# The inner norms' inverse roots kept in PSUM, and the first half's products taken as six and two

## What was changed

In the two inner norms (`st` 1 and 2) the last step of `newton` writes the inverse root into the half's PSUM bank in place of `RB`, the products read it there, and the bank is freed after the half's last product. The products of the first half come as 0 to 5 and 6 to 7, each group ahead of the addition of the squares that they followed, in place of 0 to 2, 3 to 5 and 6 to 7 behind three additions. The other norms are as before.

```diff
-    def newton(key, inv, y, tmp, v, at=slice(0, T)):
+    def newton(key, inv, y, tmp, v, at=slice(0, T), stays=False):
...
-        B.free(key, root_["v", key])
+        if not stays:
+            B.free(key, root_["v", key])
...
-        e.scalar_tensor_tensor(out=y, in0=tmp, scalar=1.5, in1=y, op0=ALU.add, op1=ALU.mult).then_inc(*root_.hit(("y", key)))
+        e.scalar_tensor_tensor(out=B[key][:, at] if stays else y, in0=tmp, scalar=1.5, in1=y, op0=ALU.add,
+                               op1=ALU.mult).then_inc(*root_.hit(("y", key)))
...
-                e.tensor_tensor(k.slot(j)[:, at], k.slot(j)[:, at], k.RB[:, at], ALU.mult).then_inc(
+                e.tensor_tensor(k.slot(j)[:, at], k.slot(j)[:, at], B["norm", st, half][:, at], ALU.mult).then_inc(
                     *hl.hit(("prod", st, j, half)))
+                if j == 7:
+                    B.free(("norm", st, half), hl["prod", st, 7, half])
...
-        newton(("norm", st, half), 1.0 / D, k.RB[:, :], k.slot(8), k.slot(9), HALF[half])
+        newton(("norm", st, half), 1.0 / D, k.RB[:, :], k.slot(8), k.slot(9), HALF[half], st in (1, 2))
...
             tile(m, half)
+            if half == 1 and m < 6:
+                products(st, 0, range((0, 6)[m - 4], (6, 8)[m - 4]))
             add_half(st, m, half)
             if (m, half) == (7, 0):
                 root_half(st, 0)
-            if half == 1 and m < 7:
-                products(st, 0, range((0, 3, 6)[m - 4], (3, 6, 8)[m - 4]))
```

## The computation

```python
def first_block(x, c, ...):
    h = rmsnorm(x, norm1_g) * (1.0 + sc1) + sh1
    mix = mixers(h @ w_in) @ w_out
    x = x + g1 * mix
    h2 = rmsnorm(x, norm2_g) * (1.0 + sc2) + sh2          # inner norm 1
    return x + g2 * conv_gated_ffn(h2, w_up, conv_w, conv_b, w_down)

def second_block(x, c_2, ...):
    h = rmsnorm_2(x, g_pre_mix) * (1.0 + sc1) + sh1       # inner norm 2
    proj = h @ w_in_2
    ...

def rmsnorm(x, g):
    return x * lax.rsqrt(jnp.mean(x * x, axis=-1, keepdims=True) + EPS) * g
```

## The kernel as it stood

| what | value |
|---|---|
| median of three runs | 1471.36 us (1471.25 to 1472.13) |
| the profiled execution, its own time | 1473.32 us |
| its span | 1471.5 us |
| granted TensorE clock over the span | 0.978 |
| TensorE busy | 1410.8 us (96%) |
| VectorE busy | 835.4 us (57%) |
| ScalarE busy | 655.6 us (45%) |
| GpSimd busy | 705.8 us (48%) |
| chain that ended last | TensorE 83%, VectorE 8%, ScalarE 4%, GpSimd 2% |

### One profiled run, no edit

One profiled execution on the slowest core, in us unless ns is written; L12 is line 12 of the kernel. 1 busy time (PEld: TensorE's weight loads), 2 busy tenths in 40 slices (PEclk: granted clock), 3 DMA queues, 4 the chain that ended last, 5 costly groups with the idle time before them and its releaser, 6 DMA issues.

```text
span 1471.5 us, 18686 instructions
## 1 busy us (share of the span) xinstructions
PE 1410.8 (96%) x7447; PEld 1190.4 (81%) x7447; DVE 835.4 (57%) x1300; ACT 655.6 (45%) x1202; POOL 705.8 (48%) x377
## 2 busy tenths in 40 slices
PE   6889989999999999899999999999999999999997
PEld 6668779888888888887778877888888888888886
DVE  5567746678888675646777976553366321312125
ACT  5355536443431341534766765456454332323232
POOL 1337554455545454543333454338806655646440
PEclk7899999999999999989999999999999999999998
DMA  9515532356565464421122321114211232232311
GB/s 337 143 40 171 178 110 87 115 200 200 172 200 200 159 213 136 136 59 58 54 62 58 86 58 58 58 58 144 91 53 58 86 115 86 88 113 86 114 58 58
DMA packets 141767, 167.62 MB, mean 114 GB/s; under 512 B 14192, under 2 KB 125424, under 8 KB 141680
## 3 DMA queue, kind: packets, MB, share of 16 engines
q1 hardware_dynamic: 141680, 166.42, 35.2%
HBM read 164.31 MB, written 2.10 MB: 113 GB/s over the span
## 4 chain that ended last, share of the span: by engine, by line
PE 83%; DVE 8%; ACT 4%; POOL 2%; issue 1%; DMA 1%; SPq 0%; DVEq 0%; ACTq 0%
PE B L550 80%; PE B L972 1%; POOL WL L2237 1%; ACT WH L1156 1%; PE B L782 1%; DVE SC L1730 1%; DVE ZF L1806 1%; DVE SC L2123 1%; DVE ZF L2098 1%; PE B L665 1%; DMA SC<-in_w_ada 1%; DVE SC L1895 0%; DVE SC L1714 0%; POOL G L2275 0%; DVE M L2096 0%
## 5 line engine op out<-in xcount | busy, mean ns | idle before, releaser
L2237 POOL TENSOR_TENSOR WL<-RAW,WH 128x512 fp32r<-128x512 f32 (+1 forms) x196 | 478.2, 2453 | 523.3 <-ACT WH L1156 479.2
L550 PE MATMUL B<-HH,WH 128*128 128x512 f32 (+2 forms) x1040 | 404.6, 392 | 5.8 <-ACT HH L1242 2.1
L550 PE MATMUL B<-HH,WL 128*128 128x512 f32 (+2 forms) x1040 | 397.9, 385 | 0.0
L550 PE MATMUL B<-HL,WH 128*128 128x512 f32 (+2 forms) x1040 | 386.7, 384 | 0.0
L550 PE MATMUL B<-ZR,WH 128*128 128x512 f32 (+1 forms) x1200 | 325.9, 359 | 0.1
L1156 ACT ACTIVATE WH<-RAW 128x512 fp32r<-128x512 f32 (+1 forms) x196 | 195.3, 1026 | 195.6 <-PE B L550 185.7
L550 PEld LDWEIGHTS B<-ZR,WH 128*128 128x128 f32 x1200 | 214.3, 189 | 33.5 <-POOL WL L2237 0.3
L550 PEld LDWEIGHTS B<-HH,WH 128*128 128x128 f32 x1040 | 197.1, 190 | 46.1 <-issue 4.1
L550 PEld LDWEIGHTS B<-HH,WL 128*128 128x128 f32 x1040 | 196.8, 189 | 39.1
L550 PEld LDWEIGHTS B<-HL,WH 128*128 128x128 f32 x1040 | 192.4, 189 | 34.6
L550 PE MATMUL B<-ZR,WL 128*128 128x512 f32 (+1 forms) x600 | 214.8, 358 | 0.0
(11 more groups left out here) (229 smaller groups left out, 1645.6 us busy)
## 6 DMA issues: line engine op xcount, KB each, us to landing
ZF<-in_w_ada SPq DMA_DIRECT2D x84, 512.0 KB, 4.6
RAW<-in_w_ff SPq DMA_DIRECT2D x32, 1024.0 KB, 5.3
RAW<-in_w_up SPq DMA_DIRECT2D x22, 1024.0 KB, 5.2
RAW<-in_w_in SPq DMA_DIRECT2D x16, 1024.0 KB, 5.0
RAW<-in_w_in SPq DMA_DIRECT2D x19, 512.0 KB, 5.1
RAW<-in_w_down SPq DMA_DIRECT2D x8, 1024.0 KB, 5.0
G<-in_w_ada SPq DMA_DIRECT2D x8, 512.0 KB, 10.3
RAW<-in_w_out SPq DMA_DIRECT2D x4, 1024.0 KB, 5.1
```

What stands on the lines that cost most here:

```text
L550: return e.matmul(out, l, r, start=start, stop=stop)
L2237: e.tensor_tensor(lo[:, at], k.RAW[:, i % 2, at], hi[:, at].bitcast(F32), ALU.subtract).then_inc(*w.hit((i, q)))
```

## Expected

The second norm was taken as the bound, TensorE waiting four times for `HH`. Terms of 2.1 + 2.5 - 1 = 3.6 us gave 1467.8 us, 8 times in 10 between 1466.4 and 1469.6 us.

## Timing with the edit

Run time stayed within half a per cent, down by 0.43%.

| | before | after |
|---|---|---|
| median of six runs each, same chip | 1471.74 us | 1467.01 us |
| all runs | 1471.15 to 1476.27 us | 1465.13 to 1468.20 us |
| ratio of times | | 0.9957 (0.9947 to 0.9967) |
| profiled execution | 1473.32 us, span 1471.5 us, clock 0.978 | 1465.13 us, span 1463.3 us, clock 0.983 |

Faster: the ratio on 1471.74 us is 6.3 us (4.9 to 7.8), the medians differ by 4.7 us.

What follows compares the result with a forecast made beforehand.

Steps and rivals of the forecast that it cites:

- VectorE's products stand behind GpSimd: Second norm: products on two SBUF tiles wait for GpSimd's subtraction; a second operand in PSUM removes about 2.1 us.
- Six products at once end ScalarE's waits between the squares: Second norm: `HH` 0 to 5 ready early, last halves of the weights' split move ahead; put at 2.5 us.
- additions that stand: Second norm: additions of squares still read SBUF alone; the reordered one at about 617.7 us meets GpSimd's pair, 1 us back.
- The time named beside the sum: Second norm: `HH` 7 ready near 621.8 us in place of 625.8, beside a sum of 3.6 us.
- Behind it TensorE is busy without a break, so the shift should last to the end: After `HH` 7 in the second norm: the 3.6 us shift should last to the kernel's end.
- The first block's norm gains nothing: First norm: no gain, as no product stood there and the last two `HH` follow the last square, paced by TensorE's tile.
- the longer hold of the bank costs nothing: The bank held longer is next taken after the products it waits for, so no cost.
- The way to a slower kernel: Both norms: six products delay the squares, additions stand, PSUM slows products: 1472.5 us; slower by over 0.2% given 0.04.

## Looking back

### Why the prediction was wrong in its sum: a term for the clock was missing

`HH` and `HL` are the high and the low part of a normed tile; VectorE's products of the tiles with the norm's inverse root (the root) come first, ScalarE makes `HH` of them, and TensorE waits for it. The stretch from TensorE's first product with `HH` to its first with `HL` in the second block's norm, from the profiled execution of each kernel (us after the first product; the last column is the time from the norm's sum to the first `HL` product):

| kernel | last two `HH` begin | norm's sum begins | first `HL` product | sum to `HL` |
|---|---|---|---|---|
| before | 6.50 | 8.13 | 16.98 | 8.85 |
| full change | 1.84 | 3.12 | 9.74 | 6.62 |
| root in the bank, old order | 4.31 | 5.94 | 14.50 | 8.56 |
| six and two, root in SBUF | 5.30 | 6.93 | 14.62 | 7.69 |
| before, TensorE's waits filled with matmuls | 6.54 | 7.83 | 14.44 | 6.61 |

The main cause: in this norm TensorE reaches its first `HL` product 7.24 us sooner (16.98 less 9.74). Of that 4.67 us are waiting for `HH` that went: TensorE starts its last four products 7.14 us after its first before, and 2.47 us after it with the change. The other 2.57 us are the clock, which no longer falls to half: 0.34 us in those four products and 2.23 us in the work behind them (8.85 less 6.62). The timed gain of 6.3 us (4.9 to 7.8) agrees with the 7.24 us, but the stretches come from one profiled execution of each kernel, and that of the changed kernel is the fastest of its six.

- VectorE's products stand behind GpSimd (they have started, but do not get on until its instruction ends) only where both inputs lie in SBUF, and a root in PSUM frees them (2.15 us forecast): right. With the old order and the root in the bank, the last `HH` came 2.19 us earlier. Before, each product that stood ended 0.28 or 0.29 us after GpSimd's pair of instructions (616.58 after 616.29 us, 621.49 after 621.21 us). In the inner norms the longest of the 32 products with the root in SBUF took 1512 ns (shortest 411, median 418); with the root in PSUM all 32 took 410 to 419 ns, so the PSUM operand itself costs nothing. The Trainium skill says the same in "SBUF — State Buffer", section "Who interferes with whom": a VectorE instruction with two SBUF inputs contends with a GpSimd instruction that reads SBUF, and one with at most one SBUF input, outside the 2-port modes, does not. The traces agree, with up to 1512 ns against 410 to 419.
- Six products at once end ScalarE's waits between the squares (2.5 us forecast), less 1 us for additions that stand: the first term was right as far as the runs can tell, the second was mis-sized. ScalarE waited 2.06 and 1.85 us for the first half's products before, 0.95 and 0.79 us with the root in the bank and the old order, and not at all with both parts. With both parts the last `HH` came 4.66 us earlier, 2.47 us more than with the bank alone, where 1.5 were forecast. The three additions of the second half took 0.42, 0.57 and 0.56 us, and 0.56, 0.78 and 0.42 before: 0.2 us less in place of 1 us more. Two of them did meet GpSimd, but each began only 0.3 us before its instruction ended (618.58 and 620.01 us) and ended 0.3 us after that; no step of the prediction says that they would fall so. So the chain of waits gave 4.7 us where 3.6 were forecast. The time named beside the sum was off as well: 3.6 us before 625.8 is 622.2 us and not 621.8; the forecast went by the 3.6.
- "Behind it TensorE is busy without a break, so the shift should last to the end": this is the step that failed. The shift did not just last, it grew from 4.7 to 7.2 us. The sum has a term for waiting alone; it put the change of the clock at nothing, without a reason, and so took the matmuls behind the waits as equally long before and after. Before, the granted clock was 0.50 from about 621 to 631 us, ten us in which half the matmuls fit; after, it was 1.00. With TensorE's waits filled with matmuls whose results nothing reads and all else left as before, the same work took 6.61 us in place of 8.85, and the whole kernel was 1.8 us faster (0.4 to 3.2). Of the two levels, 2.4 and 1.2 GHz, the Trainium skill tells in "TensorE: Matmul & The Clock Gate", section "What's actually happening"; the 9 or 10 matmuls in 2 us against 19 agree. The profile of the kernel before had shown it: the four `HH` products at 625.53 us take 1.19 us, where four take 0.81 us after the change.
- The first block's norm gains nothing, and the longer hold of the bank costs nothing: right. TensorE took 8.95 us there before and after, and no wait for a bank appears.
- The way to a slower kernel, by longer products and a delayed chain of squares: it did not come, by the 410 to 419 ns of the products and by the squares, which came earlier.

The two parts gain more together than the sum of each alone. The root in the bank alone brought 2.7 us (1.2 to 4.0), the order alone 0.9 us (0.6 slower to 2.2 faster, no difference shown), together 6.3 us. In the norm the first `HL` product came 2.48 and 2.36 us sooner with either part, and 7.24 us with both. In the order alone the six products stood for 1.83 us (3.90 less 2.07) and the two for 1.79; and in either part alone enough waiting was left that the clock still fell (8.56 and 7.69 us from the norm's sum to `HL`, 6.62 at full clock).

Two things stay open. In the profiled execution of the kernel before the clock falls a second time, in a wait of 2.46 us, and is at 0.50 from about 659 to 665 us; the 656.21 to 669.70 us between two groups of transposes last 13.49 us. After the change, with the same 2.46 us of wait, they last 10.59 us; with the bank alone 10.59, with the order alone 12.19 and with the filled waits 10.58. One profile of each can't say how often this fall comes in either kernel; it makes 2.90 us of the distance between the two profiled executions, and part of it may belong to the change. Nor do the runs show how often the clock falls in the norm itself: over all timed runs its mean was 0.979 before (25 runs), 0.982 with the filled waits (10) and 0.981 with the change (6), so the change's other executions lose some clock that its profile doesn't show.

### What to carry to other kernels

In this kernel a VectorE operation on two SBUF tensors beside a GpSimd operation that reads SBUF stood until GpSimd's instruction ended, up to 1.51 us in place of 0.42, and leaving one operand in the PSUM bank where it already lay took that away, since the bank wasn't wanted until later. When a chain of waits ahead of TensorE is shortened, read the granted clock of the stretch behind the waits as well: at 0.50 the work there took about twice as long (9 or 10 matmuls in 2 us in place of 19), and that part of the gain is in no row of waits. Two changes to one chain are to be tried together too: here the halves alone gave 2.7 us and nothing measurable, and both 6.3 us.

### What the runs showed of the hardware

- Waits that are broken by a few matmuls can cost the clock: before, TensorE waited 0.79, 1.80, 0.67 and 0.78 us with 2 to 4 matmuls in between; the clock fell in the second of these waits and was at 0.50 for about ten us. With a single wait of 0.70 us it stayed at 1.00.
- A wait of the same length did not always bring it down: 2.46 us before the second block's scores ended in 0.50 in the profile of the kernel before and in 1.00 in that of the changed one.
- What standing costs depends on where in GpSimd's instruction the VectorE instruction falls: products that met one 0.25 us after its start took 1481 and 1512 ns, additions that began 0.3 us before its end took 560 to 574 ns.
- A product that reads one operand from PSUM takes 410 to 419 ns, the same as from SBUF alone (411 at the shortest).
